# A post-norm taken in two feature halves in PSUM, with three transposes at other places, in a two-layer decoder kernel

## The chip, the cores and the metric

The kernel runs on one core of a Trainium2 chip. The metric is device microseconds (us) of one launch; lower is better. A core has a matrix engine (TensorE, in the views PE, its weight loads PEld), a vector engine (VectorE, DVE), an activation engine (ScalarE, ACT), a general engine (GpSimd, POOL) and an engine that issues most transfers here (SyncE, SP). Each engine takes its instructions in the order of its own program and waits on semaphores for the others.

## The reference

Two decoder layers on 512 rows of 1024 features, float32. Each layer is a mixer and a feed-forward net, and each of these four sub-layers stands between two norms:

```
def rms_norm(x, g):
    y = x * lax.rsqrt(jnp.mean(x * x, axis=-1, keepdims=True) + RMS_EPS)
    return y * g

for layer in range(2):
    m = mixer(rms_norm(x, norm_mix_pre[layer]))      # 0: retention and block attention, 1: forgetting attention
    x = x + rms_norm(m, norm_mix_post[layer])
    f = swiglu(rms_norm(x, norm_ffn_pre[layer]))     # hidden width 2816
    x = x + rms_norm(f, norm_ffn_post[layer])
```

The output projections of the mixers and of the feed-forward nets end in a post-norm, the addition to `x`, and the pre-norm of the next sub-layer. The four places where this happens are called boundaries 1 to 4 below (1 and 3 behind a mixer, 2 and 4 behind a feed-forward net; behind 4 there is no pre-norm). Boundary 0 is the first pre-norm.

## The kernel before

All 201 pieces of the weights ("chunks", 128 x 1024) pass through a ring of 8 slots. SP loads a chunk into `w_raw` when the chunk eight places earlier has been used by TensorE (`chunk_used`, L223). ScalarE rounds it to `w_hi` (`high`, L344), and GpSimd forms the remainder `w_lo` (`low`, L241). TensorE multiplies three times for each product: hi by hi, lo by hi, hi by lo (L841 to L843). The rows are held as four tiles of 128 rows; TensorE's output projection puts the first 512 features of tile t into PSUM bank 2t and the last 512 into bank 2t + 1.

An output projection computes the first half of the features for all tiles first. Then `last_rows` goes through the last four chunks of the second half tile by tile, so that tile 0 is finished (`y_done`) while the others are still to come. The four chunks that the next sub-layer starts with (called AFTER to AFTER+3 here, since `AFTER[b]` is the number of the first) are rounded and split on ScalarE and GpSimd in the meantime.

At a boundary each tile passes along this chain: ScalarE squares the 1024 features in PSUM and sums them (L368); GpSimd makes the reciprocal root in two small operations (L261 and L262); VectorE multiplies by it and by the gain into `work` (L607) and adds that to `x` (L610); ScalarE squares and sums `x` (L382); GpSimd makes the second reciprocal root (L261, L262); VectorE writes the normed row into `work` (L622); TensorE transposes it in eight pieces (`turn`, L870); ScalarE and VectorE write the transposed row as `h_hi` (L387) and `h_lo` (L628, which counts `h_ready`). The transposes of tiles 0 and 1 stand in `last_rows` within tile 3; those of tiles 2 and 3 stand in `first_columns`, ahead of the fourth of the four first chunks, each of which is done for the first 256 rows and then for the last 256. At boundary 4 the last tile is already squared and scaled in two halves (L576, L826, L830).

The order of each engine's work is written out by hand. On ScalarE and GpSimd the chunks and the boundaries stand in one program order: a `high` or a `low` that is written behind a boundary's operation waits for it.

Of the kernel before, what the change touches and what calls it, by code (L numbers as in the profile page):

```python
# [74 lines left out]


def build(nc, x_in, weights, norms, gn_gain, rel_bias, forget_bias, ident_in, mask_in, decay_in,
# [5 lines left out]
    with ExitStack() as ctx:  # L83
# [10 lines left out]
        def arena(name, shape, kib, dt=F32):  # L94
# [52 lines left out]
        sum_post, rstd_post = sb("sum_post", [P, 16]), sb("rstd_post", [P, 16])  # L147
        sum_pre, rstd_pre = sb("sum_pre", [P, 16]), sb("rstd_pre", [P, 16])
        minus_half, last_sum = sb("minus_half", [P, 4]), sb("last_sum", [P, 2])
# [17 lines left out]
        y_done, post_summed, post_rstd, x_updated = (  # L167
            sem(n) for n in ("y_done", "post_summed", "post_rstd", "x_updated"))
# [25 lines left out]
        last_summed = sem("last_summed")  # L194
# [40 lines left out]
        def _(pool):  # L235
# [27 lines left out]

            def post_rstds(b, t):
                q = 4 * (b - 1) + t
                if b:
                    pool.wait_ge(post_summed, q + 1)
                    rstd(rstd_post[:, q:q + 1], sum_post[:, q:q + 1], DIM, RMS_EPS, post_rstd)
# [7 lines left out]
            def boundary(b):  # L276

                for t in range(2):
                    post_rstds(b, t)
                    pre_rstds(b, t)  # L280
                post_rstds(b, 2)
                if b == 0:
                    low(0)
                    low(1)
                pre_rstds(b, 2)
                post_rstds(b, 3)
                if b == 0:
                    low(2)
                pre_rstds(b, 3)
                if b == 0:  # L290
                    low(3)
# [16 lines left out]
            for b in range(1, 4):  # L308
# [10 lines left out]
                lows(at, AFTER[b] + AHEAD)  # L319
# [3 lines left out]
            pool.wait_ge(last_summed, 1)  # L323
            own(nc.gpsimd.tensor_scalar(last_sum[:, 0:1], last_sum[:, 0:1], 1.0, RMS_EPS, ALU.mult, ALU.add))
            for t in range(TILES - 1):
                post_rstds(4, t)
            pool.wait_ge(last_summed, 2)
            own(nc.gpsimd.tensor_tensor(last_sum[:, 0:1], last_sum[:, 0:1], last_sum[:, 1:2], ALU.add))
            nc.gpsimd.tensor_tensor(rstd_post[:, 15:16], last_sum[:, 0:1], minus_half[:, 0:1], ALU.pow).then_inc(post_rstd, 1)
# [3 lines left out]
        def _(act):  # L333
# [21 lines left out]

            def sum_post_squares(b, t):
# [6 lines left out]
                if b == 4:  # L363
                    act.wait_ge(post_summed, q)
                    act.wait_ge(last_summed, 1)
# [25 lines left out]
            def boundary(b):  # L391
# [9 lines left out]
                sums(2, True, False)  # L401
# [8 lines left out]
                sums(2, False, True)  # L410
# [152 lines left out]
            highs(OUT1 + 6, FIN1 + AHEAD)  # L563
            boundary(3)
            ffn(FIN1, FT)
            highs(FOUT1 + AHEAD + 2, N_CHUNKS)

            def last_mean_square(half):

                act.wait_ge(chunk_used, N_CHUNKS if half else FOUT1 + FT // 2)  # L570

                if half:
                    act.wait_ge(post_summed, 15)
                else:
                    act.wait_ge(pre_summed, 16)
                nc.scalar.activation(squares[:, 0:SEQ], ps[:, 6 + half, :], ACT.Square, scale=DIM ** -0.5,  # L576
                                     accum_out=last_sum[:, half:half + 1]).then_inc(last_summed, 1)

            last_mean_square(0)
            for t in range(TILES - 1):  # L580
                sum_post_squares(4, t)
            last_mean_square(1)
# [5 lines left out]
        def _(vec):  # L588
# [7 lines left out]

            def post(b, t):

                q = 4 * (b - 1) + t
                row = work[:, 2 * (t % 2):2 * (t % 2) + 2, :].rearrange("p a s -> p (a s)")  # L600
                vec.wait_ge(gain_post_landed, 16 * b)
                vec.wait_ge(post_rstd, q + 1)
                if t >= 2:
                    vec.wait_ge(x_updated, q - 1)
                    if b < 4:
                        vec.wait_ge(h_turned, 4 * b + t - 1)
                own(nc.vector.scalar_tensor_tensor(  # L607
                    out=row, in0=ps[:, 2 * t:2 * t + 2, :].rearrange("p a s -> p (a s)"),
                    scalar=rstd_post[:, q:q + 1], in1=gain_post[:], op0=ALU.mult, op1=ALU.mult))
                nc.vector.tensor_tensor(x[:, t], x[:, t], row, ALU.add).then_inc(x_updated, 1)  # L610

            def pre(b, t):
# [7 lines left out]
                elif t >= 2:  # L620
# [11 lines left out]
            def boundary(b):  # L632
                if b in (2, 4):
                    vec.wait_ge(product_ready, FT * b // 2)
                if b:
                    post(b, 0)
                if b < 4:
                    pre(b, 0)
                if b:
                    post(b, 1)  # L640
                if b < 4:
                    pre(b, 1)
                    turned_low(b, 0)
                if b:
                    post(b, 2)
                if b < 4:
                    turned_low(b, 1)
                if b == 0:
# [4 lines left out]
                if b < 4:  # L653
                    pre(b, 2)
                if b:
# [574 lines left out]
```

## Time and profile before

| | |
|---|---|
| time, median of 3 runs | 1240.33 us (1238.36 to 1240.5) |
| the profiled execution | 1240.25 us, its span 1238.4 us |
| TensorE busy | 1215.7 us, 98% of the span |
| ScalarE, GpSimd, VectorE busy | 390.3, 528.6, 284.1 us |
| share of TensorE in the chain that ended last | 90% |

The span runs from the first to the last instruction, and 1.85 us of the execution's time lie around it. A busy engine is one that has an instruction running; of TensorE's idle time only little is left, and where it lies is to be read from the rows of the trace. The chain that ended last is followed back from the last instruction to what released each step.

### The profile page before, as it was taken

The numbers are of one execution on the slowest core, as the hardware profiler recorded it, in microseconds if no ns is written. First come the engines' busy times: TensorE is split into PE (matmuls) and PEld (weight loads), VectorE is DVE, ScalarE is ACT, GpSimd is POOL, SyncE is SP. The second block draws the span as 40 slices with busy tenths as digits, with TensorE's granted clock in tenths as the row PEclk, the third lists the DMA queues.
The fourth block names the chain that finished last, engine by engine and source line by source line (L and its number), as shares of the span: only waits on it lengthen the run. The fifth ranks groups of instructions, "written<-read, shape, count | busy, mean of one in ns | idle before, by whom it ended". The sixth has DMA issues, their size and how long they took to land.

```text
span 1238.4 us, 14994 instructions
## 1 busy us (share of the span) xinstructions
PE 1215.7 (98%) x5846; PEld 1007.4 (81%) x5846; DVE 284.1 (23%) x478; ACT 390.3 (32%) x585; POOL 528.6 (43%) x287
## 2 busy tenths in 40 slices
PE   7999998999999999999999999999999999999998
PEld 7888886888888888888888887677988888888886
DVE  4620056061111111000051143632411111110003
ACT  5122226344332223221242232753522333222111
POOL 4646521627444444444436353024544444444430
PEclk9999999999999999999999999999999999999999
DMA  7444202124222222223133232002323222222311
GB/s 280 127 129 135 101 1 102 69 79 142 86 102 102 87 99 102 91 97 102 68 114 125 86 103 85 17 26 66 124 92 102 101 85 102 102 86 101 102 52 68
DMA packets 33321, 118.88 MB, mean 96 GB/s; under 512 B 3667, under 2 KB 3923, under 8 KB 33148
## 3 DMA queue, kind: packets, MB, share of 16 engines
q1 hardware_dynamic: 30328, 109.94, 26.0%
q10 hardware_dynamic: 2948, 8.29, 2.5%
q8 instruction: 34, 0.56, 0.2%
q14 instruction: 11, 0.09, 0.0%
HBM read 114.81 MB, written 3.41 MB: 95 GB/s over the span
## 4 chain that ended last, share of the span: by engine, by line
PE 90%; DVE 4%; POOL 2%; ACT 2%; DMA 1%; issue 1%; DVEq 0%; ACTq 0%; POOLq 0%; SPq 0%
PE ps L841 28%; PE ps L842 27%; PE ps L843 27%; PE ps L997 2%; PE ps L963 2%; POOL w_lo L241 1%; DVE work L607 1%; DVE x L610 1%; DMA w_raw<-weights 1%; PE ps L983 1%; PE ps L1059 1%; PE ps L1050 1%; DVE work L622 1%; ACT squares L382 1%; PE ps L870 1%
## 5 line engine op out<-in xcount | busy, mean ns | idle before, releaser
L241 POOL TENSOR_TENSOR w_lo<-w_raw,w_hi 128x1024 fp32r<-128x1024 f32 x200 | 480.5, 2418 | 577.7 <-ACT w_hi L344 577.6
L841 PE MATMUL ps<-h_hi,w_hi 128*128 128x512 f32 (+1 forms) x1088 | 397.0, 365 | 2.9 <-DVE h_lo L628 2.9
L842 PE MATMUL ps<-h_lo,w_hi 128*128 128x512 f32 (+1 forms) x1088 | 396.2, 364 | 0.0
L843 PE MATMUL ps<-h_hi,w_lo 128*128 128x512 f32 (+1 forms) x1088 | 396.2, 364 | 0.0
L344 ACT ACTIVATE w_hi<-w_raw 128x1024 fp32r<-128x1024 f32 x201 | 210.5, 1056 | 358.9 <-DMA w_raw<-weights 356.9
L841 PEld LDWEIGHTS ps<-h_hi,w_hi 128*128 128x128 f32 x1088 | 205.3, 189 | 37.3 <-DVE h_lo L628 4.8
L842 PEld LDWEIGHTS ps<-h_lo,w_hi 128*128 128x128 f32 x1088 | 205.3, 189 | 32.4
L843 PEld LDWEIGHTS ps<-h_hi,w_lo 128*128 128x128 f32 x1088 | 205.3, 189 | 32.2
L841 PE MATMUL ps<-w_hi,prod_hi 128*128 128x512 f32 x352 | 137.1, 390 | 0.0
L842 PE MATMUL ps<-w_lo,prod_hi 128*128 128x512 f32 x352 | 137.0, 389 | 0.0
L843 PE MATMUL ps<-w_hi,prod_lo 128*128 128x512 f32 x352 | 137.0, 389 | 0.0
L841 PE MATMUL ps<-w_hi,h_hi 128*128 128x512 f32 x288 | 113.8, 395 | 0.0
L706 DVE TENSOR_TENSOR work<-work,ps 128x512 f32<-128x512 f32 x44 | 30.3, 688 | 362.3 <-ACT work L468 362.3
L843 PE MATMUL ps<-w_hi,h_lo 128*128 128x512 f32 x288 | 112.3, 390 | 0.0
L842 PE MATMUL ps<-w_lo,h_hi 128*128 128x512 f32 x288 | 112.1, 389 | 0.0
L468 ACT ACTIVATE work<-ps 128x512 f32<-128x512 f32 x44 | 26.3, 599 | 266.5 <-PE ps L843 266.5
L607 DVE SCALAR_TENSOR_TENSOR work<-ps,rstd_post,gain_post 128x1024 f32<-128x1024 f32 x15 | 19.2, 1283 | 267.3 <-POOL rstd_post L262 267.3
L841 PEld LDWEIGHTS ps<-w_hi,prod_hi 128*128 128x128 f32 x352 | 66.1, 188 | 13.8
L843 PEld LDWEIGHTS ps<-w_hi,prod_lo 128*128 128x128 f32 x352 | 66.1, 188 | 13.7
L842 PEld LDWEIGHTS ps<-w_lo,prod_hi 128*128 128x128 f32 x352 | 66.1, 188 | 13.5
L841 PEld LDWEIGHTS ps<-w_hi,h_hi 128*128 128x128 f32 x288 | 54.1, 188 | 11.7 <-issue 0.7
L843 PEld LDWEIGHTS ps<-w_hi,h_lo 128*128 128x128 f32 x288 | 54.1, 188 | 11.4
(115 smaller groups left out, 766.1 us busy)
## 6 DMA issues: line engine op xcount, KB each, us to landing
w_raw<-weights SPq DMA_DIRECT2D x201, 512.0 KB, 3.2
x<-x_in SPq DMA_DIRECT2D x4, 512.0 KB, 7.1
gain_pre<-norms ACTq DMA_DIRECT2D x4, 512.0 KB, 4.7
gain_post<-norms ACTq DMA_DIRECT2D x4, 512.0 KB, 4.7
out<-x SPq DMA_DIRECT2D x3, 512.0 KB, 2.6
bias_rows<-bias_row ACTq DMA_DIRECT2D x1, 1280.0 KB
decay<-decay_in ACTq DMA_DIRECT2D x1, 1024.0 KB
rel<-bias_rows ACTq DMA_DIRECT2D x1, 1024.0 KB, 7.4
```

The costliest lines, as they stand in the source:

```text
L241: nc.gpsimd.tensor_tensor(w_lo[:, c % RING], w_raw[:, c % RING], w_hi[:, c % RING].bitcast(F32), ALU.subtract).then_inc(lo_done, 1)
L344: nc.scalar.activation(w_hi[:, c % RING], w_raw[:, c % RING], ACT.Copy).then_inc(hi_done, 1)
L382: nc.scalar.activation(squares[:], x[:, t], ACT.Square, accum_out=sum_pre[:, q:q + 1]).then_inc(pre_summed, 1)
L468: nc.scalar.activation(work[:, p % 2, :], ps[:, gate_bank, :], ACT.Silu).then_inc(silu_done, 1)
L607: own(nc.vector.scalar_tensor_tensor(out=row, in0=ps[:, 2 * t:2 * t + 2, :].rearrange("p a s -> p (a s)"), scalar=rstd_post[:, q:q + 1], i ...
L610: nc.vector.tensor_tensor(x[:, t], x[:, t], row, ALU.add).then_inc(x_updated, 1)
L706: nc.vector.tensor_tensor(work[:, 2 + p % 2, :], work[:, p % 2, :], ps[:, up_bank, :], ALU.mult).then_inc(product_done, 1)
L841: mm(to, held[0], moved[0], start=start, stop=False)
L842: mm(to, held[0], moved[1], start=False, stop=False)
L843: return mm(to, held[1], moved[0], start=False, stop=stop)
L963: last = mm(ps[:, u % 4, 0:(i + 1) * P], q[:, h, cols(i)], k[:, h, 0:(i + 1) * P], start=True, stop=True)
L997: last = mm(ps[:, 5 + 2 * (hd % 2), j * P:SEQ], v[:, j, h * HEAD:(h + 1) * HEAD], probs_t[:, h % 2, j, j * P:SEQ], start=j == 0, stop=j == ...
```

## The change

The post-norm is computed in two halves. The first half of the features (banks 2t) is squared by ScalarE as soon as all of it is in PSUM, ahead of the second half (`half_squares`, four operations of 128 x 512), and VectorE multiplies it by the gain in place (`half_scale`). When a tile's second half is finished, ScalarE squares only that (128 x 512), GpSimd adds the two sums and takes the reciprocal root, VectorE multiplies the second half by the gain in place (`post_scale`), and one VectorE operation adds the row times its reciprocal root to `x`. The same code now serves boundary 4.

In the programs, `half_squares` of boundaries 1 and 3 stands ahead of the `high` of chunks AFTER to AFTER+3, and at boundaries 2 and 4 six chunks behind the middle of the second matrix. GpSimd does `low` of AFTER to AFTER+2 ahead of its part of the boundary, and that of AFTER+3 behind the first tile's reciprocal root. The transposes of tiles 0 and 1 stand in tile 2 where they stood in tile 3, and that of tile 2 stands ahead of the second of the four first chunks.

```
+HALF = [None, AFTER[1] - 4, AFTER[2] - FT // 2, AFTER[3] - 4, AFTER[4] - FT // 2]
...
+            def half_eps(b):
+
+                q = slice(4 * (b - 1), 4 * b)
+                pool.wait_ge(half_summed, 4 * b)
+                own(nc.gpsimd.tensor_scalar(half_sum[:, q], half_sum[:, q], 1.0, RMS_EPS, ALU.mult, ALU.add))
+
             def post_rstds(b, t):
                 q = 4 * (b - 1) + t
...
+                of = sum_post[:, q:q + 1]
+                pool.wait_ge(post_summed, q + 1)
+                own(nc.gpsimd.tensor_tensor(of, of, half_sum[:, q:q + 1], ALU.add))
+                nc.gpsimd.tensor_tensor(rstd_post[:, q:q + 1], of, minus_half[:, 0:1], ALU.pow).then_inc(post_rstd, 1)
...
+                half_eps(b)
+                post_rstds(b, 0)
+                if b < 4:
+                    low(AFTER[b] + AHEAD - 1)
+                pre_rstds(b, 0)
+                for t in range(1, TILES):
                     post_rstds(b, t)
                     pre_rstds(b, t)
...
-                lows(at, AFTER[b] + AHEAD)
+                lows(at, AFTER[b] + AHEAD - 1)
                 boundary(b)
                 at = AFTER[b] + AHEAD
...
+            def half_squares(b):
+
+                for t in range(TILES):
+                    q = 4 * (b - 1) + t
+                    if t == 0:
+                        act.wait_ge(chunk_used, HALF[b])
+                        act.wait_ge(pre_summed, 4 * b)
+                    else:
+                        act.wait_ge(half_summed, q)
+                    nc.scalar.activation(squares[:, 0:SEQ], ps[:, 2 * t, :], ACT.Square, scale=DIM ** -0.5,
+                                         accum_out=half_sum[:, q:q + 1]).then_inc(half_summed, 1)
...
-                nc.scalar.activation(squares[:], ps[:, 2 * t:2 * t + 2, :], ACT.Square,
+                if t == 0:
+                    act.wait_ge(half_summed, 4 * b)
+                nc.scalar.activation(squares[:, SEQ:DIM], ps[:, 2 * t + 1, :], ACT.Square, scale=DIM ** -0.5,
                                      accum_out=sum_post[:, q:q + 1]).then_inc(post_summed, 1)
...
-            highs(OUT0 + 4, FIN0 + AHEAD)
+            highs(OUT0 + 4, FIN0)
+            half_squares(1)
+            highs(FIN0, FIN0 + AHEAD)
             boundary(1)
             ffn(FIN0, 0)
-            highs(FOUT0 + AHEAD + 2, QK1 + AHEAD)
+            highs(FOUT0 + AHEAD + 2, HALF[2] + 6)
+            half_squares(2)
+            highs(HALF[2] + 6, QK1 + AHEAD)
             boundary(2)
...
+            def half_scale(b):
+
+                for t in range(TILES):
+                    vec.wait_ge(half_summed, 4 * (b - 1) + t + 1)
+                    if t == 0:
+                        vec.wait_ge(gain_post_landed, 16 * b)
+                    nc.vector.tensor_tensor(ps[:, 2 * t, :], ps[:, 2 * t, :], gain_post[:, 0:SEQ],
+                                            ALU.mult).then_inc(half_scaled, 1)
...
-                own(nc.vector.scalar_tensor_tensor(
-                    out=row, in0=ps[:, 2 * t:2 * t + 2, :].rearrange("p a s -> p (a s)"),
-                    scalar=rstd_post[:, q:q + 1], in1=gain_post[:], op0=ALU.mult, op1=ALU.mult))
-                nc.vector.tensor_tensor(x[:, t], x[:, t], row, ALU.add).then_inc(x_updated, 1)
+                nc.vector.scalar_tensor_tensor(
+                    out=x[:, t], in0=ps[:, 2 * t:2 * t + 2, :].rearrange("p a s -> p (a s)"),
+                    scalar=rstd_post[:, q:q + 1], in1=x[:, t], op0=ALU.mult, op1=ALU.add).then_inc(x_updated, 1)
...
                 for i in range(AHEAD):
+                    if i == (1 if b else AHEAD - 1):
+                        turn(b, 2)
                     if i == AHEAD - 1:
-                        turn(b, 2)
                         turn(b, 3)
...
-                        if b < 4 and t == TILES - 1 and i in (0, 2):
+                        if b < 4 and t == 2 and i in (0, 2):
                             turn(b, i // 2)
```

On ScalarE, the program order at boundary 1 is this in the kernel before (L344 is `high`, and the four rows are chunks AFTER to AFTER+3; L368 squares a tile in PSUM, L382 squares `x`):

```order
L344 ACTIVATE w_hi<-w_raw 128x1024 [waits raw_landed4]
L344 ACTIVATE w_hi<-w_raw 128x1024 [waits raw_landed5]
L344 ACTIVATE w_hi<-w_raw 128x1024 [waits raw_landed6]
L344 ACTIVATE w_hi<-w_raw 128x1024 [waits raw_landed7]
L368 ACTIVATE squares,sum_post<-ps 128x1024 [waits pre_summed,y_done]
L382 ACTIVATE squares,sum_pre<-x 128x1024 [waits post_summed,x_updated]
```

And this in the changed kernel (L372 is `half_squares`, L351 is `high`, L388 squares a tile's second half, L402 squares `x`):

```order
L351 ACTIVATE w_hi<-w_raw 128x1024 [waits raw_landed3]
L372 ACTIVATE squares,half_sum<-ps 128x512 [waits pre_summed,chunk_used]
L372 ACTIVATE squares,half_sum<-ps 128x512 [waits half_summed] x3
L351 ACTIVATE w_hi<-w_raw 128x1024 [waits raw_landed4]
L351 ACTIVATE w_hi<-w_raw 128x1024 [waits raw_landed5]
L351 ACTIVATE w_hi<-w_raw 128x1024 [waits raw_landed6]
L351 ACTIVATE w_hi<-w_raw 128x1024 [waits raw_landed7]
L388 ACTIVATE squares,sum_post<-ps 128x512 [waits half_summed,pre_summed,y_done]
```

The four `high` of AFTER to AFTER+3 now stand behind an operation that waits for the whole first half of the features.

On GpSimd, boundary 1 begins like this in the kernel before (L241 is `low`: the first row holds the last chunks ahead of the boundary, AFTER+3 among them; L261 and L262 are a reciprocal root):

```order
L241 TENSOR_TENSOR w_lo<-w_raw,w_hi 128x1024 [waits hi_done] x9
L261 TENSOR_SCALAR sum_post<-sum_post 128x1 [waits post_summed]
L262 TENSOR_TENSOR rstd_post<-sum_post,minus_half 128x1 [waits pool_step]
L261 TENSOR_SCALAR sum_pre<-sum_pre 128x1 [waits pre_summed]
L262 TENSOR_TENSOR rstd_pre<-sum_pre,minus_half 128x1 [waits pool_step]
```

And like this in the changed kernel (L243 is `low`, L270 is `half_eps`, L276 and L277 the sum of the halves and its reciprocal root):

```order
L243 TENSOR_TENSOR w_lo<-w_raw,w_hi 128x1024 [waits hi_done] x8
L270 TENSOR_SCALAR half_sum<-half_sum 128x4 [waits half_summed]
L276 TENSOR_TENSOR sum_post<-sum_post,half_sum 128x1 [waits post_summed,pool_step]
L277 TENSOR_TENSOR rstd_post<-sum_post,minus_half 128x1 [waits pool_step]
L243 TENSOR_TENSOR w_lo<-w_raw,w_hi 128x1024 [waits hi_done]
L263 TENSOR_SCALAR sum_pre<-sum_pre 128x1 [waits pre_summed]
L264 TENSOR_TENSOR rstd_pre<-sum_pre,minus_half 128x1 [waits pool_step]
```

The `low` of AFTER+3 has moved behind the first reciprocal root, and the lows of AFTER to AFTER+2 still stand ahead of it.

## Rows read from the trace of the kernel before

**Rows 1.** Page, part 1: engine, busy us, share of the span, instructions.

```profile
PE 1215.7 (98%) x5846; PEld 1007.4 (81%) x5846; DVE 284.1 (23%) x478; ACT 390.3 (32%) x585; POOL 528.6 (43%) x287
```

**Rows 2.** TensorE by stretch, boundaries 1 to 3: length, busy, granted clock, DMA.

```profile
250.00:275.00 25.00, 23.25 (x148) 1.00 0.27 85
616.00:641.00 25.00, 23.26 (x147) 1.00 0.25 85
855.00:880.00 25.00, 23.07 (x147) 1.00 0.26 85
```

**Rows 3.** Timeline of TensorE, transposes: start, length, [idle before, releaser].

```profile
256.02 1.03 PE L870 MATMUL ps<-ident,work 128*128 128x128 f32 x8
260.68 1.09 PE L870 MATMUL ps<-ident,work 128*128 128x128 f32 x8 [0.88 <-DVE work L622]
...
622.17 1.03 PE L870 MATMUL ps<-ident,work 128*128 128x128 f32 x8
...
860.90 1.03 PE L870 MATMUL ps<-ident,work 128*128 128x128 f32 x8
```

**Rows 4.** Timelines of SP, ScalarE and GpSimd around boundary 1, weight chunks.

```profile
240.03 45.18 SPq L223 DMA_DIRECT2D w_raw<-weights  x7
...
232.24 1.06 ACT L344 ACTIVATE w_hi<-w_raw 128x1024 fp32r<-128x1024 f32 x1 [4.28 <-DMA w_raw<-weights]
...
277.04 3.90 ACT L344 ACTIVATE w_hi<-w_raw 128x1024 fp32r<-128x1024 f32 x4
...
222.43 14.18 POOL L241 TENSOR_TENSOR w_lo<-w_raw,w_hi 128x1024 fp32r<-128x1024 f32 x6 [13.80 <-ACT w_hi L344]
...
278.17 7.14 POOL L241 TENSOR_TENSOR w_lo<-w_raw,w_hi 128x1024 fp32r<-128x1024 f32 x3 [5.08 <-ACT w_hi L344]
```

**Rows 5.** Timelines of VectorE, ScalarE and GpSimd, boundary 1, tiles 0 and 1.

```profile
247.81 1.28 DVE L607 SCALAR_TENSOR_TENSOR work<-ps,rstd_post,gain_post 128x1024 f32<-128x1024 f32 x1 [25.68 <-POOL rstd_post L262]
...
252.55 1.28 DVE L622 SCALAR_TENSOR_TENSOR work<-x,rstd_pre,gain_pre 128x1024 f32<-128x1024 f32 x1 [2.19 <-POOL rstd_pre L262]
...
250.39 1.06 ACT L382 ACTIVATE squares<-x 128x1024 bf16<-128x1024 f32 x1 [3.94 <-DVE x L610]
...
251.62 0.19 POOL L261 TENSOR_SCALAR sum_pre<-sum_pre 128x1 f32<-128x1 f32 x1 [3.92 <-ACT squares L382]
...
252.83 1.05 POOL L261 TENSOR_SCALAR sum_post<-sum_post 128x1 f32<-128x1 f32 x1 [0.37 <-ACT squares L368]
```

**Rows 6.** Timelines of ScalarE and GpSimd at boundary 2, of SP at boundary 3.

```profile
611.48 1.02 ACT L368 ACTIVATE squares<-ps 128x1024 bf16<-128x1024 f32 x1 [1.05 <-PE ps L843]
...
605.28 2.39 POOL L241 TENSOR_TENSOR w_lo<-w_raw,w_hi 128x1024 fp32r<-128x1024 f32 x1 [3.29 <-ACT w_hi L344]
...
844.92 25.18 SPq L223 DMA_DIRECT2D w_raw<-weights  x5
```

**Rows 7.** Timelines of ScalarE and VectorE at boundary 4, tiles 2 and 3.

```profile
1227.42 1.02 ACT L368 ACTIVATE squares<-ps 128x1024 bf16<-128x1024 f32 x1 [4.33 <-PE ps L843]
...
1232.86 0.60 ACT L576 ACTIVATE squares<-ps 128x512 bf16<-128x512 f32 x1 [4.32 <-PE ps L843]
...
1233.65 0.69 DVE L826 TENSOR_TENSOR work<-ps,gain_post 128x512 f32<-128x512 f32 x1 [0.97 <-ACT squares L576]
```

**Rows 8.** Timelines of GpSimd and VectorE, 45 to 50 us.

```profile
43.16 7.55 POOL L241 TENSOR_TENSOR w_lo<-w_raw,w_hi 128x1024 fp32r<-128x1024 f32 x3
...
46.27 0.69 DVE L726 TENSOR_TENSOR ret_qk<-ps,rotary 128x512 f32<-128x512 f32 x1 [2.52 <-PE ps L843]
...
48.43 2.83 DVE L734 TENSOR_TENSOR ret_qk<-ret_qk,turned 128x512 f32<-128x512 f32 x1
```

**Rows 9.** TensorE by stretch at the end (columns as Rows 2), and its timeline at the start.

```profile
1235.00:1236.00 1.00, 0.00 (x0) 1.00 0.00 0
1236.00:1237.00 1.00, 0.00 (x0) 0.56 0.83 307
...
9.07 1.88 PE L870 MATMUL ps<-ident,work 128*128 128x128 f32 x8
```

More of the change, by code:

```diff
@@ L276, in boundary @@
             def boundary(b):
-                for t in range(2):
+                if b == 0:
+                    pre_rstds(b, 0)
+                    pre_rstds(b, 1)
+                    low(0)
+                    low(1)
+                    pre_rstds(b, 2)
+                    low(2)
+                    pre_rstds(b, 3)
+                    low(3)
+                    return
+                half_eps(b)
+                post_rstds(b, 0)
+                if b < 4:
+                    low(AFTER[b] + AHEAD - 1)
+                pre_rstds(b, 0)
+                for t in range(1, TILES):
                     post_rstds(b, t)
                     pre_rstds(b, t)
[L281 to L291, printed above, removed]
             own(nc.gpsimd.memset(minus_half[:], -0.5))
@@ L322, in _ @@
             lows(at, N_CHUNKS)
[L323 to L329, printed above, removed]
+            boundary(4)
         @block.scalar
@@ L400, in boundary @@
                 sums(1, True, True)
-                sums(2, True, False)
                 if b == 0:
@@ L409, in boundary @@
                     high(2)
-                sums(2, False, True)
+                sums(2, True, True)
                 if b == 0:
@@ L562, in _ @@
             attention(FOX, TILES * MOBA, KT, {2: lambda: copy_v(0, 2), 3: lambda: copy_v(1, 3)})
-            highs(OUT1 + 6, FIN1 + AHEAD)
+            highs(OUT1 + 6, FIN1)
+            half_squares(3)
+            highs(FIN1, FIN1 + AHEAD)
             boundary(3)
             ffn(FIN1, FT)
[L566 to L582, printed above, removed]
+            highs(FOUT1 + AHEAD + 2, HALF[4] + 6)
+            half_squares(4)
+            highs(HALF[4] + 6, N_CHUNKS)
+            boundary(4)
             act.wait_ge(x_updated, 17)
@@ L660, in boundary @@
                     turned_low(b, 3)
+                    return
+                if b == 2:
+                    vec.wait_ge(product_ready, FT)
+                half_scale(b)
+                for t in range(2):
+                    post(b, t)
+                    pre(b, t)
+                turned_low(b, 0)
+                turned_low(b, 1)
+                for t in range(2, TILES):
+                    post(b, t)
+                    pre(b, t)
+                turned_low(b, 2)
+                turned_low(b, 3)
             def evacuate(to, bank, scale=None):
@@ L817, in _ @@
             ffn(FIN1, FT)
-            vec.wait_ge(product_ready, 2 * FT)
+            half_scale(4)
             for t in range(TILES - 1):
                 post(4, t)
-            vec.wait_ge(x_updated, 14)
-            for half in range(2):
-                at = slice(half * SEQ, (half + 1) * SEQ)
-                vec.wait_ge(last_summed, half + 1)
-                own(nc.vector.tensor_tensor(work[:, 2 + half, :], ps[:, 6 + half, :], gain_post[:, at], ALU.mult))
+            post_scale(4, TILES - 1)
+            vec.wait_ge(half_scaled, 16)
+            vec.wait_ge(post_scaled, 16)
             vec.wait_ge(post_rstd, 16)
@@ L830, in _ @@
                 nc.vector.scalar_tensor_tensor(
-                    out=x[:, TILES - 1, at], in0=work[:, 2 + half, :], scalar=rstd_post[:, 15:16],
+                    out=x[:, TILES - 1, at], in0=ps[:, 6 + half, :], scalar=rstd_post[:, 15:16],
                     in1=x[:, TILES - 1, at], op0=ALU.mult, op1=ALU.add).then_inc(x_updated, 1)
```

47 lines of the change are left out of this document (15 added, 32 removed).

## The prediction, made before the changed kernel ran

> **What bounds the kernel now.** I read the page's busy line first. TensorE is busy for 98% of the span [rows 1], so the time can only fall where TensorE waits, and rises wherever it is made to wait. The change touches the four boundaries, so the next view is TensorE by stretch. Each of boundaries 1 to 3 holds 25 us with 23.25, 23.26 and 23.07 us of work [rows 2]: TensorE waits 1.75, 1.74 and 1.93 us there, 5.4 us in all. That is the most that boundaries 1 to 3 can give. The timeline says who is late: the transposes of tile 0 begin without a wait at 256.02, those of tile 1 wait 0.88 us for VectorE's normed row at 260.68 [rows 3]; the remaining 0.87 or so lies behind tile 3, before `first_columns`. So today the chain of tile 0 has slack, and that of tile 1 is about a microsecond late.
>
> Next come the engines that feed this chain. A tile takes TensorE 5.44 us, the distance of two tile ends (1227.42 to 1232.86) [rows 7].
>
> **The change part by part.** *Moved transposes.* They stand one tile, 5.44 us, earlier. Without waits tile 0's would begin at 256.02 - 5.44 = 250.58 at boundary 1, 622.17 - 5.44 = 616.73 at 2, and 860.90 - 5.44 = 855.46 at 3 [rows 3]. Tile 1's follow after the eight transposes (1.03) and half a tile (2.72). So the chain must be faster by several microseconds, or TensorE stands still.
>
> *The new chain of a tile*, hop by hop, start to start:
> - square of half a tile to the next engine, 1232.86 to 1233.65: 0.79 [rows 7]. That row has the shape of the new operation. A full tile's square, as that of x from 250.39 to 251.62, took 1.23 [rows 5].
> - two small GpSimd operations to VectorE, 251.62 to 252.55: 0.93 [rows 5]. The addition of the two sums takes the place of the addition of epsilon.
> - x update, one operation with a PSUM and an SBUF input and an SBUF output. Not in the trace; nearest is L607, 1.28, with the same sources [rows 5]. I take 1.28 and 0.03 to ScalarE, 1.31. Bounds: 1.1 and 1.5. The row from L607 to the square of x, 247.81 to 250.39, was 2.58, so 1.27 goes away.
> - square of x to GpSimd 1.23; reciprocal root 0.93; normed row 1.28 and 0.05 to TensorE, 1.33 [rows 5].
>
> Sum: 0.79 + 0.93 + 1.31 + 1.23 + 0.93 + 1.33 = 6.52 us. `post_scale` (0.69, the shape of L826 [rows 7]; it writes PSUM, which no VectorE row does, so 0.6 to 1.3) lies beside the 0.93 on GpSimd: nothing at 0.69, up to 0.4 a tile at the upper end. `half_scale` has seven chunks of 5.44 us to spare at boundaries 2 and 4, and at 1 and 3 it lies beside the queue described below, so it costs nothing at either bound.
>
> *Boundary 2.* Tile 0 is done when ScalarE starts on it, 611.48; GpSimd is free, its last low ahead of the boundary having started at 605.28 and taken 2.39 [rows 6]. The low of AFTER+3 (2.4) now starts behind the first root at about 613.1 and ends at 615.5; the sum for the second root comes at 611.48 + 0.79 + 0.93 + 1.31 + 1.23 = 615.74, so the low is just hidden. Transposes at 611.48 + 6.52 = 618.00 against 616.73: TensorE waits 1.27. Tile 1's square starts at 616.92 and its sum reaches GpSimd at 617.71, while VectorE writes tile 0's normed row from 616.67 to 617.95. The trace shows what then happens: the small operation at 252.83 took 1.05 instead of 0.19, until the normed row begun at 252.55 was done [rows 5]. So the sum is ready at about 618.0, VectorE starts the update at 618.74, and the transposes come at 618.74 + 1.31 + 1.23 + 0.93 + 1.33 = 623.54. TensorE could start them at 618.00 + 1.03 + 2.72 = 621.75: it waits 1.79. Tile 2's transposes come a tile (5.44) and a half-width chunk (about half of that) behind its end, 8.1 against 6.5, so they do not wait, and tile 3's come later still; `h_ready` now has the rest of tile 2 and all of tile 3 as cover and waits no more. 3.06 in place of 1.74: **+1.3**.
>
> *Boundaries 1 and 3.* Here a queue forms ahead of the chain. Before, the highs of AFTER, AFTER+1 and AFTER+2 ran as their chunks landed, that of AFTER+1 at 232.24; GpSimd did six lows in a row from 222.43 [rows 4]. Now these highs stand behind `half_squares`, which waits for the first half of the features: SP, released by the same count, issues at 240.03 [rows 4]. From there: four squares with 0.79 each, 3.16; first high and hand-over, 1.06 + 0.08; three lows in a row 7.14 (278.17, three) [rows 4]; epsilon 0.28 (0.19 [rows 5] and a hand-over of some 0.09); sum and root 0.93. VectorE can start the update of tile 0 at 240.03 + 12.65 = 252.68, where its predecessor started at 247.81 [rows 5]. ScalarE is no later than that: four highs take 3.90 [rows 4], so it is done with them at 247.1. Then 1.31 + 1.23 + 0.93 + 1.33 = 4.80: transposes at 257.48, against 250.58. TensorE waits 6.90. The low of AFTER+3 is again just covered. Tile 1: its half square waits in ScalarE's queue for the square of x of tile 0 and is done at 256.0; its small operations on GpSimd meet tile 0's normed row (256.15 to 257.43), update at about 258.2, transposes 263.0, possible from 257.48 + 1.03 + 2.72 = 261.23: wait 1.8. 8.7 in place of 1.75: +6.95. At boundary 3 the count stands at 844.92 [rows 6]; the same 17.45 later is 862.37 against 855.46, so 6.91 + 1.8 in place of 1.93: +6.8. **Together +13.75.**
>
> *Boundary 4.* No lows stand there, and the last tile's operations behind its second half are the same in number and shape as before (half square, sum, root, scale, two updates): **0**. Epsilon and the scaling of first halves lie in the long stretch before it.
>
> *TensorE's clock after the long waits.* In the trace the granted clock is 1.00, which is 2.4 GHz, in all of rows 2. Behind the last matmul (the square that follows it starts at 1232.86 [rows 7]) it stays at 1.00 up to 1236 and has a mean of 0.56 in the stretch from there to 1237 [rows 9]: with no more work it fell to the lower level, 1.2 GHz. A wait of 6.9 us leaves TensorE idle for longer than it was there when the clock fell. What a restart costs: at the start of the kernel eight transposes took 1.88 instead of 1.03 [rows 3, 9]. If all 3.75 us of work up to tile 1's transposes ran at half rate, they would take 3.75 more, of which 1.8 is wait anyway: 0 to 2.0 for each of two boundaries. I take 0.8 each, since the rate should return on the way: **+1.6**. The Trainium skill, "TensorE: Matmul & The Clock Gate", section "HAM oscillation — how this bites in real kernels", says that a burst of matmuls behind a long wait starts cold each time. By that rule alone, taken at its worst for both waits, the time would be 1259.3, and with the clock left at 2.4 GHz 1255.3; the end of this trace shows the fall, and no row here shows a return after a wait in mid-kernel.
>
> Sum: 1.3 + 13.75 + 1.6 = 16.65 on the profiled 1240.25 (span 1238.4 and 1.85 around it), 0.08 under the median of the runs: **1256.9 us**.
>
> **The rivals.**
> - *The clock doesn't matter* (it stays, or the second wait swallows the loss): 1255.3. For it: the 1.8 us of cover. Against: rows 9.
> - *The x update is held up by a low.* GpSimd starts the low of AFTER+3 right behind the root, about 0.1 us before VectorE starts the update. VectorE's L734, both inputs in SBUF, took 2.83 in the middle of lows; L726, one input in PSUM, kept its 0.69 beside them [rows 8]. The update has one input in PSUM, so I expect no hold-up. If it is held up all the same, tile 0 loses about 2.1 at three boundaries: 1263.2.
> - *No queue at 1 and 3*, so that each costs what 2 costs: 3 x 1.3, 1244.2. For it: the chunks are in SBUF early (232.24). Against: the order of ScalarE's and GpSimd's programs, which leaves nothing to chance.
> - *Faster.* The shorter chain catches up with the moved transposes and all 5.4 us of waits vanish: 1234.8. This is decided by tile 0's chain from the end of its tile: it must be under 5.25 us at boundary 2 (616.73 - 611.48), where the rows give 6.52, and the three lows must not stand ahead of it at 1 and 3. It would need each of six hops to be 0.2 shorter than its row.
>
> **How the numbers follow.** Forecast with a clock loss 0.58; clock without effect 0.25; held-up update 0.07; no queue 0.06; faster 0.03; 0.01 for something else near no change. The bounds of the two unshown operations (x update 0.2 either way, `post_scale` up to 0.4 in tiles 0 and 1 of boundary 2 and tile 1 of the others) move the sum by -1 to +2, and the clock by -1.6 to +2.4. The range 1251 to 1261 holds the first two cases and leaves out most of the others. Faster by over 0.2% (2.5 us, about what a measurement of this kernel can tell from no change) 0.03, within it 0.03, slower 0.94; the no-queue case lies just on the slower side.
>
> **What would show it.** In the changed profile, TensorE should wait some 7 us ahead of tile 0's transposes at boundaries 1 and 3 and about 1.3 at 2, near 1.8 ahead of tile 1's at each, and nothing at `h_ready`. GpSimd should show three lows back to back that begin some 4.3 us after the first half's count, and only then the sum of the halves; the x update should take 1.28. A granted clock below 1.00 behind the long waits would show the clock's part. The forecast is wrong if highs of AFTER run ahead of `half_squares`, if the lows are shorter, or if the update is longer than 1.5.

## The result and the profile after

The changed kernel takes 1253.45 us (median of 4 runs, 1252.93 to 1254.13); the kernel before, on the same chip, 1240.22 (4 runs, 1238.36 to 1240.5). The ratio is 1.0114, interval 1.01 to 1.0128: slower by 13.2 us, where 16.65 were forecast. Of 19 later runs of the kernel before, 11 lie at 1238.3 to 1238.8 us and 8 at 1240.0 to 1240.7, and three of the four used here lie with the upper ones, so some of the difference depends on which executions are compared. The profiled execution has a span of 1251.6 and a time of 1253.46. In the views of the changed kernel L863 to L865 are the three products, L892 the transposes, L633 the update of `x`, L647 the normed row and L225 SP's load of a chunk; SPq is SP's queue.

The page's first part is nearly that of [rows 1], so the engines do nearly the same work in a longer span:

```profile
PE 1218.7 (97%) x5846; PEld 1011.0 (81%) x5846; DVE 286.5 (23%) x493; ACT 392.9 (31%) x615; POOL 524.2 (42%) x290
```

The stretches of the three boundaries, the third 7 us later than in [rows 2] since it comes later (length, TensorE's busy time, the other engines, granted clock, DMA share, GB/s):

```profile
250.00:275.00 25.00, 18.71 (x88) 15.71 (x87) 12.29 (x12) 7.46 (x14) 9.76 (x17) 0.80 0.19 58
616.00:641.00 25.00, 22.07 (x110) 18.10 (x109) 11.96 (x11) 9.21 (x17) 7.17 (x14) 1.00 0.14 43
862.00:887.00 25.00, 18.71 (x93) 16.15 (x93) 13.16 (x12) 7.46 (x14) 9.05 (x17) 0.86 0.22 74
```

TensorE stands idle for 6.29, 2.93 and 6.29 us, where before it was 1.75, 1.74 and 1.93. At boundaries 1 and 3 the clock has a mean below 1.00 as well. TensorE's timeline, the transposes of tiles 0 and 1 at each boundary and the last matmul ahead of the first:

```profile
250.41 0.39 PE L865 MATMUL ps<-w_hi,h_lo 128*128 128x512 f32 x1
257.10 1.97 PE L892 MATMUL ps<-ident,work 128*128 128x128 f32 x8 [6.29 <-DVE work L647]
...
263.58 1.03 PE L892 MATMUL ps<-ident,work 128*128 128x128 f32 x8
...
625.19 1.09 PE L892 MATMUL ps<-ident,work 128*128 128x128 f32 x8 [1.20 <-DVE work L647]
...
630.76 1.09 PE L892 MATMUL ps<-ident,work 128*128 128x128 f32 x8 [1.73 <-DVE work L647]
...
868.39 1.97 PE L892 MATMUL ps<-ident,work 128*128 128x128 f32 x8 [6.29 <-DVE work L647]
...
874.73 1.03 PE L892 MATMUL ps<-ident,work 128*128 128x128 f32 x8
```

One wait of 6.29 at boundaries 1 and 3, two short ones at 2, and tile 0's transposes behind the long waits take 1.97 in place of 1.09. Tile 1's then show no wait: the matmuls ahead of them ran so slowly that the row was there.

How the queue ahead of tile 0 looks at boundary 1, in the timelines of ScalarE, GpSimd and VectorE:

```profile
239.96 0.60 ACT L372 ACTIVATE squares<-ps 128x512 bf16<-128x512 f32 x1 [14.69 <-PE ps L865]
...
240.68 0.60 ACT L372 ACTIVATE squares<-ps 128x512 bf16<-128x512 f32 x1
...
242.71 3.89 ACT L351 ACTIVATE w_hi<-w_raw 128x1024 fp32r<-128x1024 f32 x4
...
243.84 7.11 POOL L243 TENSOR_TENSOR w_lo<-w_raw,w_hi 128x1024 fp32r<-128x1024 f32 x3 [11.88 <-ACT w_hi L351]
251.03 0.20 POOL L270 TENSOR_SCALAR half_sum<-half_sum 128x4 f32<-128x4 f32 x1
251.31 0.19 POOL L276 TENSOR_TENSOR sum_post<-sum_post,half_sum 128x1 f32<-128x1 f32 x1
...
252.11 2.35 POOL L243 TENSOR_TENSOR w_lo<-w_raw,w_hi 128x1024 fp32r<-128x1024 f32 x1
...
252.27 1.28 DVE L633 SCALAR_TENSOR_TENSOR x<-ps,rstd_post,x 128x1024 f32<-128x1024 f32 x1 [4.37 <-POOL rstd_post L277]
```

ScalarE idles for 14.69 us until the first halves are there, and the lows of AFTER to AFTER+2 stand in a block from 243.84 to 250.95, ahead of the sum that tile 0 needs. In the kernel before the first two of them close the row of six of [rows 4], and the third was done at 241.39:

```profile
239.00 2.39 POOL L241 TENSOR_TENSOR w_lo<-w_raw,w_hi 128x1024 fp32r<-128x1024 f32 x1 [2.39 <-ACT w_hi L344]
```

Where the 13.18 us on the path arose is read by marks that both traces have. ScalarE's first work on tile 0 at boundary 2 moved from 611.48 [rows 6] to 618.59 (+7.11, boundary 1); SP's count at boundary 3 from 844.92 [rows 6] to 851.40 (only +6.48); the last half square from 1232.86 [rows 7] to 1246.04 (+13.18, so +6.70 for boundary 3). Behind it nothing changed: 5.56 us to the end of the span, before 5.54. Timelines of the changed kernel:

```profile
618.59 0.60 ACT L388 ACTIVATE squares<-ps 128x512 bf16<-128x512 f32 x1 [1.06 <-PE ps L865]
...
851.40 0.33 SPq L225 DMA_DIRECT2D w_raw<-weights  x1
...
1246.04 0.60 ACT L388 ACTIVATE squares<-ps 128x512 bf16<-128x512 f32 x1 [4.75 <-PE ps L865]
```

Between the first two marks the distance shrank by 0.63, although boundary 2 costs more than before. In between lies a fall of the clock, at attention scores, in the profiled execution of before; a fall at these scores also stands in the profiles of e1 to e5 below and is missing in those of the changed kernel, e6 and e7, so it does not follow the change. TensorE by stretch, of before and then of the changed kernel, the same stretch of attention scores:

```profile
764.00:768.00 4.00, 4.00 (x19) 2.97 (x17) 0.99 (x2) 1.30 (x2) 2.38 (x1) 1.00 0.14 28
768.00:772.00 4.00, 4.00 (x10) 1.78 (x9) 2.50 (x8) 0.91 (x3) 0.00 (x0) 0.57 0.27 103
```

```profile
776.00:780.00 4.00, 4.00 (x19) 2.42 (x18) 3.28 (x10) 1.20 (x4) 0.00 (x0) 1.00 0.29 113
```

In the timelines these scores and their masks reach from 768.29 to 772.60 before (4.31 us) and from 776.52 to 779.14 after (2.62 us): 1.69 us. So boundary 2 costs 1.69 - 0.63 = +1.06, and the three boundaries together 7.11 + 1.06 + 6.70 = 14.9 us; 13.2 is what remains of it when the two profiled executions are set against each other, since the fall is in one of them only.

### The profile page after: what moved, and what is told of

It reads as the page before. It is cut to its first block, busy times and chain, and to the rows that moved or that the text cites. A ratio compares the mean times of both kernels' runs of the same rounds, so it can differ in the third digit from the quotient of the medians.

```text
span 1251.6 us, 15032 instructions
## 1 busy us (share of the span) xinstructions
PE 1218.7 (97%) x5846; PEld 1011.0 (81%) x5846; DVE 286.5 (23%) x493; ACT 392.9 (31%) x615; POOL 524.2 (42%) x290
## 4 chain that ended last, share of the span: by engine, by line
PE 93%; POOL 2%; DVE 2%; ACT 2%; issue 1%; DMA 0%; DVEq 0%; POOLq 0%; ACTq 0%; SPq 0%
PE ps L863 28%; PE ps L865 28%; PE ps L864 28%; PE ps L1020 2%; PE ps L986 2%; POOL w_lo L243 1%; PE ps L892 1%; PE ps L1006 1%; PE ps L1082 1%; PE ps L1073 1%; DVE work L647 1%; DMA x<-x_in 0%; ACT squares L372 0%; ACT squares L402 0%; DVE work L707 0%
## 5 line engine op out<-in xcount | busy, mean ns | idle before, releaser
L243 POOL TENSOR_TENSOR w_lo<-w_raw,w_hi 128x1024 fp32r<-128x1024 f32 x200 | 480.6, 2421 | 592.6 <-ACT w_hi L351 592.4
L863 PE MATMUL ps<-h_hi,w_hi 128*128 128x512 f32 (+1 forms) x1088 | 396.8, 365 | 0.3 <-DVE h_lo L653 0.3
L865 PE MATMUL ps<-h_hi,w_lo 128*128 128x512 f32 (+1 forms) x1088 | 396.1, 364 | 0.0
L351 ACT ACTIVATE w_hi<-w_raw 128x1024 fp32r<-128x1024 f32 x201 | 209.6, 1056 | 307.4 <-DMA w_raw<-weights 304.6
L863 PEld LDWEIGHTS ps<-h_hi,w_hi 128*128 128x128 f32 x1088 | 205.2, 189 | 33.4 <-DVE h_lo L653 0.9
L865 PEld LDWEIGHTS ps<-h_hi,w_lo 128*128 128x128 f32 x1088 | 205.2, 189 | 32.7
L863 PE MATMUL ps<-w_hi,prod_hi 128*128 128x512 f32 x352 | 137.1, 390 | 0.0
L865 PE MATMUL ps<-w_hi,prod_lo 128*128 128x512 f32 x352 | 136.9, 389 | 0.0
L863 PE MATMUL ps<-w_hi,h_hi 128*128 128x512 f32 x288 | 115.6, 401 | 0.0
L865 PE MATMUL ps<-w_hi,h_lo 128*128 128x512 f32 x288 | 113.6, 395 | 0.0
L864 PEld LDWEIGHTS ps<-w_lo,prod_hi 128*128 128x128 f32 x352 | 66.1, 188 | 13.8
L865 PEld LDWEIGHTS ps<-w_hi,prod_lo 128*128 128x128 f32 x352 | 66.1, 188 | 13.7
L863 PEld LDWEIGHTS ps<-w_hi,prod_hi 128*128 128x128 f32 x352 | 66.1, 188 | 13.6
L863 PEld LDWEIGHTS ps<-w_hi,h_hi 128*128 128x128 f32 x288 | 55.2, 192 | 12.0 <-issue 0.7
L865 PEld LDWEIGHTS ps<-w_hi,h_lo 128*128 128x128 f32 x288 | 54.9, 191 | 11.8
L864 PEld LDWEIGHTS ps<-w_lo,h_hi 128*128 128x128 f32 x288 | 55.2, 191 | 11.3
```

The source lines that it names most:

```text
L243: nc.gpsimd.tensor_tensor(w_lo[:, c % RING], w_raw[:, c % RING], w_hi[:, c % RING].bitcast(F32), ALU.subtract).then_inc(lo_done, 1)
L351: nc.scalar.activation(w_hi[:, c % RING], w_raw[:, c % RING], ACT.Copy).then_inc(hi_done, 1)
L863: mm(to, held[0], moved[0], start=start, stop=False)
L864: mm(to, held[0], moved[1], start=False, stop=False)
L865: return mm(to, held[1], moved[0], start=False, stop=stop)
```

## The experiments

My theory was that two things make the time: the transposes were moved up further than the chain of tile 0 became shorter, and at boundaries 1 and 3 four half squares put three weight chunks, high and low part, ahead of that chain. The rivals were that the new post-norm is itself slow, that moving the transposes alone is the cost, and that the clock behind the long waits takes nothing or nearly all. The runs of the kernel before in the two sets below have medians of 1239.1 and 1238.76 (19 runs each).

**e1: the half squares behind the three highs.**

```
-            highs(OUT0 + 4, FIN0)
+            highs(OUT0 + 4, FIN0 + 3)
             half_squares(1)
-            highs(FIN0, FIN0 + AHEAD)
+            highs(FIN0 + 3, FIN0 + AHEAD)
...
-            highs(OUT1 + 6, FIN1)
+            highs(OUT1 + 6, FIN1 + 3)
             half_squares(3)
-            highs(FIN1, FIN1 + AHEAD)
+            highs(FIN1 + 3, FIN1 + AHEAD)
```

> The changed kernel, but at boundaries 1 and 3 the four half squares stand behind the high of AFTER+2 and ahead of that of AFTER+3. Queue theory (the highs and lows held behind the half squares are what makes boundaries 1 and 3 dear): these two become like boundary 2, with TensorE waiting 1.2 us ahead of tile 0's transposes and 1.7 ahead of tile 1's, 2.9 in place of 1.75 before, so 3 x 1.2 over the kernel before: about 1243.6, and no fall of the clock at the boundaries. Rival (the chain itself, not the queue, is too long for transposes moved by a tile): tile 0's wait stays near 6 us and the time near 1253.

Measured: 1242.1 us, ratio 1.0025 (1.0016 to 1.0035). TensorE's timeline at boundary 1, and GpSimd's:

```profile
252.01 1.09 PE L892 MATMUL ps<-ident,work 128*128 128x128 f32 x8 [1.21 <-DVE work L647]
...
257.57 1.09 PE L892 MATMUL ps<-ident,work 128*128 128x128 f32 x8 [1.72 <-DVE work L647]
...
242.88 0.19 POOL L270 TENSOR_SCALAR half_sum<-half_sum 128x4 f32<-128x4 f32 x1 [1.20 <-ACT squares L372]
246.23 0.19 POOL L276 TENSOR_TENSOR sum_post<-sum_post,half_sum 128x1 f32<-128x1 f32 x1 [3.15 <-ACT squares L388]
```

Tile 0's sum on GpSimd moves from 251.31 to 246.23, and it now waits for ScalarE's square, not behind the lows. All three boundaries have the waits of boundary 2 (1.19 to 1.21 and 1.71 to 1.72), and the clock stays at 1.00 there. So the queue is the cause of 11.3 us (1253.45 against 1242.1), the clock's part with it. e1 still lies 3.0 us above the kernel before of its own set: these are the two waits of each boundary, 2.93 idle in place of some 1.8, three times. Together that is 14.3 us, near the 14.9 found by the marks.

**e2: e1 with the transposes at the places of before.**

```
-                        if b < 4 and t == 2 and i in (0, 2):
+                        if b < 4 and t == TILES - 1 and i in (0, 2):
...
-                    if i == (1 if b else AHEAD - 1):
+                    if i == AHEAD - 1:
```

> As the run with the half squares later, and all transposes at the places of the kernel before. Chain theory: the new chain (6.5 us for tile 0, some 7 for tile 1) is shorter than the 8.2 to 10.9 us of cover there, so the waits ahead of tiles 0 and 1 and at the first columns vanish (5.4 us less), and tile 3's transposes, whose rows now come behind those of tile 2 on VectorE, may wait about 0.7 each: 1235 to 1237. Rival (the post-norm in PSUM gives nothing by itself): 1240.

Measured: 1235.77 us, ratio 0.9973 (0.9963 to 0.9984). The transposes of tiles 0 to 2 wait for nothing; only tile 3's do, at each boundary. TensorE, boundary 1:

```profile
256.27 1.03 PE L892 MATMUL ps<-ident,work 128*128 128x128 f32 x8
...
274.20 1.09 PE L892 MATMUL ps<-ident,work 128*128 128x128 f32 x8 [1.01 <-DVE work L647]
```

The new post-norm, with the order of ScalarE's and VectorE's programs that came with it, is therefore a gain of 3.3 us by itself. That it is slow is refuted.

**e3: e1 with the transposes between the two places.** Tile 0 two quarter tiles later than in the change, tile 1 three, tile 2 one block of columns later.

```
-                        if b < 4 and t == 2 and i in (0, 2):
-                            turn(b, i // 2)
+                        if b < 4 and (t, i) in ((2, 2), (3, 1)):
+                            turn(b, t - 2)
...
-                    if i == (1 if b else AHEAD - 1):
+                    if i == (2 if b else AHEAD - 1):
```

> As the run with the half squares later, tile 0's transposes in the middle of tile 2, tile 1's behind the first chunk of tile 3, tile 2's ahead of the third first chunk. By the chain's lengths nothing is late: cover of 8.1 us for tile 0 against 6.5, 7.8 for tile 1 against 7.0, tile 2 and 3 with half a microsecond to spare. All 5.4 us of waits vanish: about 1235. Rival: a hop that was read too short leaves waits of about a microsecond at each boundary, 1238.

Measured: 1231.79 us, ratio 0.9942 (0.9929 to 0.9956), faster than both kernels and than I expected. TensorE by stretch around the three boundaries:

```profile
230.00:300.00 70.00, 70.00 (x418) 62.34 (x417) 24.03 (x24) 29.19 (x45) 38.20 (x30) 1.00 0.33 106
600.00:660.00 60.00, 60.00 (x373) 54.07 (x372) 20.98 (x21) 21.39 (x30) 30.96 (x27) 1.00 0.33 110
835.00:905.00 70.00, 70.00 (x417) 62.38 (x416) 25.41 (x26) 30.78 (x47) 34.89 (x29) 1.00 0.30 98
```

TensorE never stops. Of profiled spans, 1231.6 against 1238.4 (both with the fall of the clock), 6.8 us are gained, more than the 5.42 of idle that [rows 2] show. A likely reason, an estimate from rows: idle time is counted from the end of a matmul, which is 0.39 after its start, while the next one would start 0.23 after it, so a wait costs 0.16 more than it shows; and eight transposes behind a wait take 1.09, not 1.03. With two waits at each of three boundaries that is 6 x 0.22 = 1.3, together 6.7, if the second wait, ahead of the first columns, is put at the same price.

**e4: the kernel before with the changed places alone.**

```
-                        if b < 4 and t == TILES - 1 and i in (0, 2):
+                        if b < 4 and t == 2 and i in (0, 2):
...
                     if i == AHEAD - 1:
-                        turn(b, 2)
                         turn(b, 3)
```

with `turn(b, 2)` one block after the first, as in the change.

> The kernel before with the changed kernel's places for the transposes and nothing else of it. Its chain has tile 0's normed row ready 8.5 us behind the tile's end, against 5.25 of cover: wait 3.3; tile 1 3.05; and the rounding of tile 0's transposed row stands behind the square of tile 2 on ScalarE, which makes the first columns wait some 1.7. 8.05 in place of 1.75 at three boundaries: +18.7, about 1259. Rival (the new places are harmless, the loss comes from the halves alone): 1240.

Measured: 1257.19 us, ratio 1.0143 (1.0128 to 1.0159). TensorE's timeline at boundary 1, and a row of ScalarE's:

```profile
254.20 1.09 PE L870 MATMUL ps<-ident,work 128*128 128x128 f32 x8 [3.15 <-DVE work L622]
261.00 1.09 PE L870 MATMUL ps<-ident,work 128*128 128x128 f32 x8 [2.95 <-DVE work L622]
271.82 0.39 PE L841 MATMUL ps<-h_hi,w_hi 128*128 128x256 f32 x1 [1.53 <-DVE h_lo L628]
...
265.90 1.93 ACT L387 ACTIVATE h_hi<-ps 128x1024 fp32r<-128x1024 f32 x2
```

7.63 us of waits in place of 1.75, so some 6 at each boundary. The first two waits come of the longer chain, the third of an order: ScalarE's program of the kernel before has the square of tile 2 ahead of the rounding of tile 0's transposed row, which so begins only at 265.90. The changed kernel has it behind (`sums(2, True, True)` stands behind `turned_high(b, 1)`), which makes this order a part of the change too; by the row it is worth up to 1.53 us a boundary at the new places, but no run tried it alone. With the old chain and order the places cost 18; with the new ones and no queue (e1 against e2) 6.3.

**e5: the long wait filled.** The changed kernel with products that change nothing, ahead of tile 0's transposes:

```
+                        if b in (1, 3) and t == 2 and i == 0:
+                            for _ in range(24):
+                                mm(ps[:, 7, 0:P], ident[:], ident[:], start=True, stop=True)
                         if b < 4 and t == 2 and i in (0, 2):
```

> The changed kernel, with 24 products of the identity with itself (each two records of the trace, 0.113 us apart, so about 5.4 us in all) ahead of tile 0's transposes at boundaries 1 and 3, into a bank that is written from its start later, so that nothing of the output changes. They stand inside the wait of 6.29 us. If the granted clock fell because TensorE stood idle and that cost about 1.0 us at each of the two boundaries, the clock now stays at 1.00 in 250 to 266 us and 862 to 878 us, tile 0's transposes still start near 257.1 and 868.4 us, tile 1's wait about 1.7 us, and the time is about 1251.4 us, 2 us below the changed kernel's 1253.45. If the lower clock cost nothing on the path (tile 1's wait would have been there anyway), the time stays at 1253 to 1253.6. If the products overrun the wait, tile 0's transposes start later by the overrun, and the rows show it.

Measured: 1252.61 us (4 runs: 1251.76, 1251.87, 1253.35 and 1253.9), ratio to before 1.0105 (1.0088 to 1.0122). TensorE's timeline at boundaries 1 and 3, and its stretch at boundary 1:

```profile
250.72 5.52 PE L928 MATMUL ps<-ident 128*128 128x128 f32 x48
...
257.16 1.09 PE L892 MATMUL ps<-ident,work 128*128 128x128 f32 x8 [0.93 <-DVE work L647]
...
262.61 1.09 PE L892 MATMUL ps<-ident,work 128*128 128x128 f32 x8 [1.60 <-DVE work L647]
...
869.11 1.09 PE L892 MATMUL ps<-ident,work 128*128 128x128 f32 x8 [0.92 <-DVE work L647]
...
874.55 1.09 PE L892 MATMUL ps<-ident,work 128*128 128x128 f32 x8 [1.61 <-DVE work L647]
```

```profile
250.00:265.00 15.00, 12.47 (x87) 11.02 (x86) 7.08 (x7) 4.93 (x8) 7.49 (x11) 1.00 0.01 1
```

The clock stays at 1.00 at both boundaries, and tile 0's transposes start as late as before the filling (257.16 for 257.10). The distance from tile 0's transposes to tile 1's is 5.45 in place of 6.48 at boundary 1, 1.03 less, and 5.44 in place of 6.34 at boundary 3, 0.90 less. So the clock cost 1.9 us in all. The medians alone, 0.84 us apart, would not show it: ahead of boundary 3 the profiled execution has the fall of the clock described above (0.57 in 776 to 780 us), which the one of the changed kernel has not.

**e6: the queue alone**, the changed kernel with the places of before (the edit of e2 without that of e1).

> The changed kernel with the transposes at the places of before: the half squares, the order of ScalarE and the update of x stay as changed. My theory: what the queue on ScalarE and GpSimd costs is only what sticks out beyond the place at which the transposes stand. At boundaries 1 and 3 tile 0's normed row comes at 257.1 us where the transposes of before started at 256.02 without a wait, so a wait of about 1.1, then 1.6 to 1.7 for tile 1, 2.7 in place of 1.75; at boundary 2 only tile 3 waits, about 1.0. In all 0.5 to 2 us above before, 1239.5 to 1241.5 us. Rival: the queue costs its full 7 us at boundaries 1 and 3 wherever the transposes stand: about 1250 us.

Measured: 1241.56 us, ratio 1.0022 (1.0012 to 1.0031), just above what my theory gave (1239.5 to 1241.5) and far from the rival's 1250. TensorE's timeline, boundary 1:

```profile
257.25 1.09 PE L892 MATMUL ps<-ident,work 128*128 128x128 f32 x8 [0.85 <-DVE work L647]
262.70 1.09 PE L892 MATMUL ps<-ident,work 128*128 128x128 f32 x8 [1.61 <-DVE work L647]
...
277.08 1.09 PE L892 MATMUL ps<-ident,work 128*128 128x128 f32 x8 [1.00 <-DVE work L647]
```

I had left out tile 3's wait at boundaries 1 and 3. Tile 0's row comes when it came in the changed kernel (257.25 and 257.10), but TensorE has other work until 256.4. The queue costs 5.8 us here (against e2) and 11.3 at the changed places: the two parts of the change make each other dearer.

**e7: the places of e3 in the kernel before.**

```
-                        if b < 4 and t == TILES - 1 and i in (0, 2):
-                            turn(b, i // 2)
+                        if b < 4 and (t, i) in ((2, 2), (3, 1)):
+                            turn(b, t - 2)
...
+                    if i == (2 if b else AHEAD - 1):
+                        turn(b, 2)
                     if i == AHEAD - 1:
-                        turn(b, 2)
                         turn(b, 3)
```

> The kernel before, with only the places of the transposes of the fastest experiment so far: tile 0 ahead of tile 2's third chunk, tile 1 ahead of tile 3's second, tile 2 ahead of the third block of first columns. If the shorter post-norm is needed for those places, tile 0 waits about 0.4 us (its row came at 254.20 with the places of the change, and the place is now at 253.8), tile 1 about 1.3 and the first columns 0.9 to 1.5, so 2.6 to 3.2 at each boundary where before has 1.75: 1242 to 1244 us. If the places alone bring the gain, it comes out near that experiment, 1232 to 1234 us.

Measured: 1240.33 us, ratio 1.0008 (0.9999 to 1.0018): no measurable change, and neither expectation. Tile 0 waits 0.50 and tile 1 1.58 at boundary 1, as I had worked out to 0.3 (2.08 shown in place of 1.75), but the third wait, ahead of the first columns, is gone: three quarter tiles of matmuls stand between tile 1's transposes and these columns now, before it was two. e3 with the new post-norm at the same places is 8.5 us faster, so its whole gain needs both parts together: the post-norm alone gave 3.3 (e2), the places alone nothing.

## Why the prediction was right, step by step

- **TensorE is the bound, and moved transposes have to be paid for by a shorter chain.** Right: they could start at 250.41 + 0.23 = 250.64, forecast 250.58. Wrong is that 5.4 us is the most that boundaries 1 to 3 can give: e3 gained 6.8.
- **The chain of a tile is 6.52 us.** Right. GpSimd and VectorE at boundary 2:

```profile
619.43 0.19 POOL L276 TENSOR_TENSOR sum_post<-sum_post,half_sum 128x1 f32<-128x1 f32 x1 [4.28 <-ACT squares L388]
...
620.38 1.28 DVE L633 SCALAR_TENSOR_TENSOR x<-ps,rstd_post,x 128x1024 f32<-128x1024 f32 x1 [0.37 <-POOL rstd_post L277]
623.85 1.28 DVE L647 SCALAR_TENSOR_TENSOR work<-x,rstd_pre,gain_pre 128x1024 f32<-128x1024 f32 x1 [2.19 <-POOL rstd_pre L264]
```

  From ScalarE's start at 618.59 the hops are 0.84, 0.95, 3.47 (forecast 1.31 + 1.23 + 0.93 = 3.47) and 1.34 to the transposes at 625.19: 6.60.
- **Boundary 2, +1.3.** Right: shown waits of 1.20 and 1.73 for 1.27 and 1.79, and +1.06 on the path.
- **The queue at boundaries 1 and 3, +13.75, and the clock, +1.6.** The mechanism was right and the sizes a little off: 15.35 forecast, 7.11 + 6.70 = 13.8 measured. From SP's count at boundary 1 (240.10 in the changed trace) to the transposes it was 17.0 in place of 17.45, nearly all of the difference in the four half squares, which took 2.75 (239.96 to 242.71), not 3.16. Tile 1's row came 5.45 behind tile 0's when the clock stayed up (e5), for 5.52. The clock took 1.03 and 0.90, for 0.8 each. The rest, as far as is known, is that the waits of before were set against the sum by their shown idle time; they cost more (e3), by about 0.4 at each boundary. The wait of 1.8 that was forecast ahead of tile 1's transposes is not to be seen at boundaries 1 and 3: the slow matmuls fill it, and it comes back (1.60 and 1.61) when the clock stays up (e5).
- **Boundary 4, 0.** Right.
- **The sum.** 14.9 us of the forecast 16.65 are found in the three boundaries; the remaining step to the measured 13.2 is the clock's fall near 768 us, which was in the profiled execution of before, from which the sum started. I had read the clock only at the boundaries and at the end. So of the 3.45 us that the forecast lies too high, about half is size, at boundaries 1 and 3 above all, and the other half is the chance of which executions were compared.
- **The rivals.** *The x update held up by a low* is refuted: at 252.27 it ran in 1.28 beside the low that began at 252.11. *The clock doesn't matter* is refuted by e5's rows (1.9 us) and not by the time: 1253.45 lies nearer to its 1255.3 than to the forecast 1256.9. *No queue* is what e1 built: 1242.1, where the rival gave 1244.2. *Faster* fails on the chain of 6.60 at boundary 2 and on the lows at 1 and 3, as priced; but e3 shows that its mechanism, all waits gone, was to be had without the queue, with tile 0's place two quarter tiles, 2.7 us, later and those of tiles 1 and 2 later as well.

On the update of x and its neighbours, GpSimd and VectorE at boundary 1 of the changed kernel, tile 1:

```profile
255.90 1.55 POOL L277 TENSOR_TENSOR rstd_post<-sum_post,minus_half 128x1 f32<-128x1 f32 x1
...
255.75 1.28 DVE L647 SCALAR_TENSOR_TENSOR work<-x,rstd_pre,gain_pre 128x1024 f32<-128x1024 f32 x1 [2.20 <-POOL rstd_pre L264]
```

The root took 1.55 us here and 0.56 at 251.58 for tile 0: it was held while VectorE's normed row, with two inputs from SBUF, ran from 255.75 to 257.03. The update, with one input in PSUM, and the low at 252.11 did not hold each other. The Trainium skill, "SBUF — State Buffer", section "SBUF: two separate sides", tells of a port pair that VectorE and GpSimd share and lock for a whole instruction when VectorE reads two inputs from SBUF; both rows agree with it.

On the clock, rows of the changed kernel at boundary 1 (TensorE by stretch):

```profile
251.00:253.00 2.00, 0.00 (x0) 0.00 (x0) 0.73 (x1) 0.00 (x0) 1.80 (x4) 0.96 0.00 0
253.00:254.00 1.00, 0.00 (x0) 0.00 (x0) 0.56 (x1) 0.41 (x1) 1.00 (x1) 0.50 0.00 0
...
262.00:263.00 1.00, 1.00 (x4) 0.80 (x3) 1.00 (x2) 0.00 (x0) 0.00 (x0) 0.50 0.00 0
263.00:264.00 1.00, 1.00 (x7) 0.78 (x7) 0.63 (x1) 0.00 (x0) 0.00 (x0) 0.95 0.00 0
```

In the wait the clock fell from 1.00 (2.4 GHz) to 0.50 (1.2 GHz), and TensorE worked at 0.50 from 257.10 to about 263, so that tile 1's transposes came 2.73 us later than at full rate (257.10 + 1.03 + 2.72 = 260.85 against 263.58), of which 1.70 were wait anyway (in e5, 262.61 against 257.16 + 1.03 + 2.72 = 260.91). The Trainium skill, "TensorE: Matmul & The Clock Gate", section "HAM oscillation — how this bites in real kernels", says that work behind a long wait starts cold; the trace agrees. It leaves open what such a start costs where the next instruction would have waited: here 1.03 of 2.73 us. In e4 such a fall cost nothing:

```profile
633.35 1.09 PE L870 MATMUL ps<-ident,work 128*128 128x128 f32 x8 [1.36 <-DVE work L622]
```

At its boundary 2 the clock fell shortly behind the first wait (a mean of 0.60 in 628 to 632 us), and at boundaries 1 and 3 it stayed at 1.00. Yet tile 1's transposes come 6.80 us behind tile 0's at all three (626.55 to 633.35, 254.20 to 261.00, 871.41 to 878.21); only the wait ahead of them is 1.36 in place of 2.95.

## What to carry to other kernels

A long operation that is done early can cost more than it saves if it stands in an in-order queue ahead of work that was waiting to be done: ask for each operation moved up what is queued behind it and who reads that. Moving a consumer up and shortening its producer's chain are one change: place the consumer where the new chain ends (here between the old place and the changed one, 0.6% below before), not where the old slack seemed to be. And when two traces are set against each other, read the clock over the whole span first.

## What the runs showed of the hardware that I had not expected

- **The clock can fall while TensorE is shown busy.** In the profiled execution of before TensorE's shown busy share is 4.00 of 4 us from 764 to 768 and from 768 to 772, yet the clock has a mean of 0.57 in the second stretch, right behind eight matmuls that held only 8 rows (`8*128`, the last at 767.98). In e5's profile it is the same place (the last of them at 775.28, 0.57 in 776 to 780). In the changed kernel's the same eight matmuls stand from 774.47 to 776.20 and no fall follows. It costs 1.69 us in the trace. What lets the clock fall there stays open; no run changed these matmuls.
- **A wait costs about 0.2 us more than the idle time shown**, an estimate from e3 (6.8 gained on 5.42, six waits) by the reckoning given there.
